# A two-layer decoder step on eight cores: the second layer's input weights issued together, ahead of the first unit of the selected branch

## The diff under test

In the sample part of the first layer GpSimd, after the selected branch's first four gathers, waits for the products of the compressed branch's last group (`'u', NG - 1`), issues five rows of the second layer's `w_in`, waits for that group's values (`'pv', NG - 1`), and issues the other three. The issue at the end of each unit is gone. Bytes, buffers and readers are the same.

```diff
@@ pool_gathers
     for u in range(4):
         pool_gather(e, P, l, 1, u)
+    if l + 1 < DEPTH:
+        e.wait_ge(P.pe_q.s, P.pe_q.at((l, 'u', NG - 1)))
+        for kc in range(5):
+            pool_w_in(e, P, l + 1, kc)
+        e.wait_ge(P.pe_q.s, P.pe_q.at((l, 'pv', NG - 1)))
+        for kc in range(5, 8):
+            pool_w_in(e, P, l + 1, kc)
     for u in range(NU):
         G = u // 2
         e.wait_ge(P.pe_k.s, P.pe_k.at((l, 'xt', u)))
@@
         if u + 4 < NU:
             pool_gather(e, P, l, 1, u + 4)
-        if l + 1 < DEPTH:
-            pool_w_in(e, P, l + 1, u)
```

## The program it belongs to

```
for l in range(DEPTH):                       # DEPTH = 2, shared weights for prompt and samples
    h = rmsnorm(x, w_norm[l]) @ w_in[l]      # w_in[l]: 1024 x 3096, float32
    glu, z_a, b_in, z_b, q, rows, gates, z_c = split(h)
    y_a = conv_mixer(glu, ...);  y_b = pool_mixer(b_in, ...)
    # per sample: compressed blocks of 2,048 cached rows, their scores, the best 8 blocks of 64
    o_c = attend(q, compress(cache_cmp[l][page_table]))
    idx = top_k(importance(o_c's probabilities), 8)
    o_s = attend(q, cache_slc[l] at idx)     # the selected branch: gathered blocks
    o_w = attend(q, cache_win[l])            # the last 256 rows
    o   = gates[0] * o_c + gates[1] * o_s + gates[2] * o_w
    x   = x + concat(y_a * silu(z_a), y_b * silu(z_b), o * silu(z_c)) @ w_out[l]
```

## Where the time went without the edit

| | |
|---|---|
| time, median of 3 runs | 1977.8 us (1974.24 to 2035.55) |
| the profiled execution's own time | 1966.31 us |
| its span (slowest core, number 2) | 1964.5 us; the 8 cores 1937.4 to 1964.5 us |
| busy: PE, DVE, ACT, POOL | 1426.0, 783.4, 845.4, 509.4 us |
| software queue (q0) | 24,128 packets, 75.58 MB, 23.0% of 16 engines' span |
| issues of `w_in` | 16, each 774.0 KB, median 33.1 us from issue to landing |
| gathers of `cache_slc` | 16, median 17.5 to 18.8 us to landing |

### One profiled run, no edit

How to read it: one execution, slowest core, us unless ns; L and a number is a source line. 1 busy time by engine, 2 the same in 40 slices (tenths; PEclk the granted TensorE clock), 3 DMA queues, 4 the chain that set the end, 5 groups by cost and what they waited for, 6 DMA issues and landing times.

```text
span 1964.5 us, 36809 instructions; the slowest of 8 cores (1937.4 to 1964.5 us)
## 1 busy us (share of the span) xinstructions
PE 1426.0 (73%) x11582; PEld 786.6 (40%) x11728; DVE 783.4 (40%) x2189; ACT 845.4 (43%) x1564; POOL 509.4 (26%) x577
## 2 busy tenths in 40 slices
PE   0468787785778888666646787797767788886776
PEld 0234343342334444454523343343323444445554
DVE  0244342436545443233223443334465554423332
ACT  0243332223457778333324432322235577764333
POOL 3246455642000000110202555646330000002010
PEclk9989898996899999877658898999868999998777
DMA  9312710258423221594871134112683232119655
GB/s 169 92 41 63 157 58 20 57 117 163 111 65 102 66 67 63 97 178 81 143 138 60 55 71 136 52 38 60 146 159 96 67 102 66 60 39 157 118 105 91
DMA packets 122289, 183.03 MB, mean 93 GB/s; under 512 B 47472, under 2 KB 97578, under 8 KB 115674
## 3 DMA queue, kind: packets, MB, share of 16 engines
q0 software_dynamic: 24128, 75.58, 23.0%
q1 hardware_dynamic: 97978, 105.10, 18.6%
HBM read 216.76 MB, written 49.22 MB: 135 GB/s over the span
## 4 chain that ended last, share of the span: by engine, by line
PE 45%; DVE 15%; issue 12%; POOL 9%; ACT 8%; DMA 7%; SPq 2%; DVEq 1%; ACTq 0%; POOLq 0%
PE ps L692 7%; PE ps L1645 7%; PE ps L704 4%; PE ps L773 4%; PE ps L1684 4%; PE ps L1959 3%; DMA KT<-cache_slc,arena 3%; PE ps L1940 3%; PE ps L1656 3%; ACT arena L2035 2%; POOL arena L927 2%; ACT arena L1724 2%; DMA VCX<-c_ov_p 2%; DVE arena L1044 1%; POOL arena L980 1%
## 5 line engine op out<-in xcount | busy, mean ns | idle before, releaser
L1724 ACT ACTIVATE arena<-ps 128x512 bf16<-128x512 f32 (+4 forms) x788 | 421.5, 601 | 193.5 <-PE ps L1684 127.4
L1684 PEld LDWEIGHTS ps<-VX,arena 128*128 128x128 bf16 x2896 | 160.6, 99 | 177.1 <-issue 133.5
L1684 PE MATMUL ps<-VX,arena 128*128 128x65 bf16 x2896 | 210.1, 196 | 19.3 <-ACT arena L1724 10.4
L1656 PE MATMUL ps<-arena,KA 128*128 128x512 bf16 x494 | 187.9, 387 | 42.5 <-DVE arena L1818 39.0
L692 PE MATMUL ps<-arena 128*128 128x512 bf16 x866 | 200.7, 386 | 6.5 <-DVE arena L1124 3.7
L1852 POOL MEMSET arena<- 128x1568 bf16 x2 | 2.8, 1409 | 619.1 <-SPq L243 619.1
L773 PE MATMUL ps<-arena 128*128 128x512 bf16 (+2 forms) x762 | 155.3, 361 | 4.0 <-ACTq L243 3.4
L1645 PE MATMUL ps<-arena 128*128 128x512 bf16 x494 | 136.8, 424 | 21.0 <-DVE arena L1818 9.2
L692 PEld LDWEIGHTS ps<-arena 128*128 128x128 bf16 x896 | 88.5, 100 | 108.9 <-issue 12.2
L1940 PE MATMUL ps<-identb,arena 128*128 128x128 bf16 x896 | 85.9, 270 | 56.3 <-ACT arena L2035 43.0
L704 PE MATMUL ps<-arena 128*128 128x512 bf16 x486 | 123.0, 413 | 0.7 <-issue 0.2
(11 more groups left out here) (358 smaller groups left out, 2392.6 us busy)
## 6 DMA issues: line engine op xcount, KB each, us to landing
arena<-w_in POOLq DMA_DIRECT2D x16, 774.0 KB, 33.1
stage<-xp SPq DMA_DIRECT2D x16, 512.0 KB, 4.5
arena<-qT_d SPq DMA_DIRECT2D x128, 64.0 KB, 3.2
arena<-xp SPq DMA_DIRECT2D x16, 512.0 KB, 4.5
x<-arena SPq DMA_DIRECT2D x16, 512.0 KB, 2.6
stage<-x SPq DMA_DIRECT2D x16, 512.0 KB, 4.3
arena<-x SPq DMA_DIRECT2D x16, 512.0 KB, 4.0
y_p<-arena SPq DMA_DIRECT2D x16, 512.0 KB, 2.6
```

What stands on the lines that cost most here:

```text
L1656: i = e.matmul(b[:], P.KA[:, g, keys], P.QA[qt % 3][g].rearrange("p a b -> p (a b)"), start=True, stop=mask is None)
L1684: i = e.matmul(bank[:, h4 * 65:(h4 + 1) * 65], pt[:, h4 * 128:(h4 + 1) * 128], P.VX[:, kt, 1 if kind == 'w' else 0, g, :], start=first and ...
L1724: e.activation(P.PT[C_PT[u]][0:rows, :], P.PS[C_BANK[u]][0:rows, :], AF.Exp, scale=0.125).then_inc(a.s, a.up((l, 'exp') + u))
```

## Timing with the edit

Change in run time: +0.71%.

| | before | after the change |
|---|---|---|
| median of 20 runs | 1976.6 us | 1989.5 us |
| ratio of times | | 1.0071, 95% interval 1.0039 to 1.0103 |
| first unit's transposes to the last unit's, mean of 8 cores | 60.2 us | 72.2 us |
| first unit's transposes to the second layer's first entry work (the barrier's release) | 83.7 us | 94.7 us |
| first unit's transposes to the second layer's first projection (L773) | 103.8 us | 114.8 us |

The account below looks back on a forecast made before the run. GpSimd's DMA queue was taken to bound the first layer's sample tail: +12 us to the barrier, or +7 with cheaper rows, less 1 to 2 back, net about +8, so 1986 us, 8 times in 10 between 1975 and 1999.

Parts of the forecast that it names:

- What bounds the stage: First layer's sample-part tail: GpSimd's DMA queue sets the pace and TensorE only waits, until 999.1 us for unit 7's gather.
- The sum: GpSimd's queue: first four gathers through at 937 us, eight rows to 978, the rest to 1011 instead of 999, +12 us.
- What comes back later: Second layer's start: quieter queues perhaps give back 1 to 2 us; its rows had already landed before its first projection.
- The size: Whole kernel: net about +8 us, giving 1986 us.
- That discount: Weight rows in GpSimd's queue: under full load nearer 4.6 us each than 5.1, making the loss +7 instead of +12 us.
- the head start: GpSimd's queue: the eight rows are issued from about 929 us on instead of 946 to 1001.5, and the queue's dip goes.
- The rival: Gathers behind the rows starve TensorE, whose lower clock lasts well into the second layer: near 2020 us; slower by over 2%, 0.04.

Follow-up runs that it names:

- the kernel with the waits alone: Against the kernel before: GpSimd's two new waits stand ahead of unit 0, but the weight rows stay at the unit ends; 1970.8 us in one run.

## Review

### Why the prediction was right

**The main cause.** The change made the kernel slower, by 0.7% (1.0039 to 1.0103). GpSimd's software queue carries the gathers, the windows and the weight rows, and the landings that the traces show on it around this stage come in the order of issue, without an exception on any core of the six kernels. With the change all eight weight rows stand ahead of the gathers of units 4 to 7; before, three stood ahead of the last gather and five behind it. Two kernels with the rows issued no earlier than before tell the price: with all eight issued right after gather 4, and so ahead of the last gather, the last unit started 82.5 us after the first; with three ahead of it, as before the change, 60.2 us. That is 22.3 us for five rows, 4.5 us each. The change also starts the rows early, ahead of the first unit, and that gives part back: its last unit starts at 72.2 us, 10.3 us sooner than with the same eight rows issued after gather 4. What is left is a loss of 12.0 us at the last unit and 11.0 us at the layer's barrier.

**What bounds the stage.** The prediction said that TensorE only waits for this queue there. It held: with the change TensorE waited 25.8 us for unit 4's gather on core 2, and for 15 us no compute engine did any work while the DMA engines were full.

**The sum.** It put a gather at 5.9 us, a row at 5.1 and a window at 4.8, had the eight rows through 41 us after the first unit and the last gather 12 us late. Measured: the last row had landed 40.8 us after the first unit (mean of the cores; 41.3 on core 2), and the last unit started 12.0 us late as a mean of the eight cores, 10.0 on core 2, from whose rows the sum was made. That 12 met 12 is partly luck, since two errors cancel. Five more rows ahead of the last gather cost 22.3 us, where rows of 5.1 us would make it 25.5. And the early start saved 10.3 us, where the sum implies 13.5 (25.5 less 12). A part of both errors can be seen in the landings, as means of the cores: in the full queue the rows landed 4.8 us apart and not 5.1, and the fourth gather landed 2.1 us after the first unit's start, where the sum had it through by then, as it was on core 2 (0.4 us after, before the change). The rest was not taken apart.

**What comes back later.** The prediction gave 1 to 2 us back at the second layer's entry, from quieter queues. This step failed, at a small price. From the barrier to the first projection it is 20.1 us before and after, as means of the eight cores. On core 2 the load of `w_norm` landed in 3.8 us instead of 5.3 and the entry was 2.0 us shorter, but over the eight cores this evens out. About 1 us did come back, ahead of the barrier: from the last unit to the barrier it was 23.5 us before, 22.5 after. Before, GpSimd's drain held the barrier on five cores until the rows had landed; with the change on none.

**The size.** The text forecast +8 us: a middle between 12 and the 7 that rows of 4.6 us would give, less what comes back. By the sum's own terms eight rows of 4.6 us give 8 and not 7. That discount was the weak step: it made the rows cheaper and left the head start whole, while both were smaller than in the sum. The stage lost 11.0 us and the whole kernel about 14 (8 to 20). The forecast of 1986 us lies 3.5 us under the measured 1989.5, and its range, 1975 to 1999, holds it.

**The rival.** The prediction's way to a clear slowdown was a clock that stays low well into the second layer. On core 2 the granted clock was 0.50 (the 1.2 GHz level) from 955 to 970 us, where TensorE did nothing, but 0.98 from 1045 to 1060 us (0.86 before), and the time from the first projection to the end was 920.7 us, beside 921.0 before. On core 3 the clock was 0.83 in the same 15 us (1.00 before) and 0.89 from 1200 to 1500 us (0.86 before), so it did not stay low there either. A loss of a few us in the second layer is neither shown nor excluded: on core 3 the time from the first projection to the end was 924.2 us, beside 914.5 before, and over the cores of the four other kernels it scatters from 910.1 to 927.3.

**A bound that the prediction did not see.** It counted the five rows behind the last gather as off the path, and had the units end some 10 us after that gather whatever stands behind it. That holds for the change, which leaves no row behind it, but not for the kernel before, where the rows' end already held the barrier on five of eight cores. With all eight rows behind the last gather, that gather came 13.9 us earlier than before and the kernel was no faster (ratio 1.0025, 0.9993 to 1.0056): GpSimd's drain at the layer's barrier came last on all eight cores, on each 1.40 us after the last row had landed. So the kernel before stood at the balance of the two ends. With three rows issued early and the other five behind the last gather both ends moved: the kernel took 1953.3 us beside 1962.3 for the kernel before on the same chip, ratio 0.9953 (0.9932 to 0.9974). So an early start of the prefetch was worth 9 us with three rows, and the change turned it into a loss by putting all eight ahead of the gathers.

The Trainium skill, page "DMA: Bandwidth & Descriptors", section "Two DMAs through the same engine are not ordered", says that within one queue of a DMA engine descriptors start in order. The traces show landings and not starts, and these fit it: gather 4, issued 8 us after the last of the eight rows, landed at 973.3 us on core 2, 5.0 us after the last row, which landed at 968.3 us.

### What to carry to other kernels

A prefetch that nobody waits for soon still takes its full transfer time from whatever is issued behind it in the same queue: count the bytes ahead of each load that is waited for, and fill the queue's idle stretch with only as much as fits there (here starting early saved 8.1 us with three rows, as many as stood ahead of the last gather before, and 10.3 us with eight, of which the five more cost 22.3 us). Then look at the queue's own end as well: a barrier with a drain can hold the next stage until the last transfer lands, so that moving a prefetch behind the critical loads gains nothing if the queue as a whole ends no sooner.

### What the runs showed of the hardware that was not expected

GpSimd's drain at the barrier took part in the path through its outstanding transfers. With eight rows issued by 953.9 us behind the last gather, GpSimd had nothing left to compute after about 973.6 us on core 2, yet ScalarE was released at 1009.56 us, 1.4 us after the last row's landing at about 1008.1. The distance is the same wherever this drain came last: 1.40 us in 23 core traces, five of the kernel before, eight of this one, five of the kernel with the waits alone and five of the one with three rows early.

SyncE's drain did not behave so. Where it came last before the change, on core 2, it was 0.6 us behind the issue of the samples' store (issued at 1021.23, release at 1021.82 us), shorter than that store's 1.9 us to landing, so SyncE's drain did not wait for its transfer.
